# Expert loop on one core: a down product placed inside the next gate/up product, and gate rows ahead of the gather copy

## The chip, the cores and the metric

One NeuronCore of a Trainium2 chip runs the whole kernel. The metric is device time in microseconds of one execution, of which the hardware profiler's span is a little less. TensorE multiplies, ScalarE and VectorE work on rows, GpSimd issues the indirect DMAs (gather of rows, adding of rows to memory), SyncE loads weights. Each engine works through its own program and meets the others at semaphores.

## What is computed

One step of a two-layer model on 640 tokens of width 1024 (512 latent, 128 context). Layer 0 mixes with latent attention, layer 1 with neighbourhood attention. Behind each stands a mixture of 16 experts of which every token takes two, and that is where the change lies:

```python
def grouped_moe(h, w_router, router_bias, w_gate, w_up, w_down):
    ...
    gates = jnp.sum(jax.nn.one_hot(top_e, N_EXPERTS, dtype=jnp.float32) * w_sel[..., None], axis=1)
    act = jax.nn.silu(jnp.einsum('td,edf->tef', t, w_gate)) * jnp.einsum('td,edf->tef', t, w_up)
    act = act * gates.astype(act.dtype)[..., None]
    return jnp.einsum('tef,efd->td', act, w_down).reshape(shp)
...
        xc = xc + g_f_c * grouped_moe(hc, w_router, router_bias, moe_w_gate[layer], moe_w_up[layer], moe_w_down[layer])
        xs = xs + g_f_s * grouped_moe(hs, w_router, router_bias, moe_w_gate[layer], moe_w_up[layer], moe_w_down[layer])
```

The vector `g_f` (the gate row) is one for context tokens and another for latent tokens. After layer 1 a last RMS norm gives the outputs.

## The kernel before

The expert stage works on tiles of 128 token rows that belong to one expert. The first 15 tiles (`STAT`) have fixed experts and are written out; the rest, whose number depends on the routing, run in a loop of `trips` passes with two tiles each. Tiles are numbered from 0 here: 0 to 14 are static, a loop of one pass has the gate/up products of tiles 15 and 16 and the down products of tiles 14 and 15, and the down product of tile 16 stands behind the loop.

A tile goes this way. GpSimd gathers its 128 rows. TensorE transposes them (`rows_T`, 8 transposes at L758 into banks 3 and 4), ScalarE and VectorE each copy half of the result (L1566, L2113) to `gatT`. TensorE runs the gate/up product (`gateup`, L1166) in KD = 8 steps into bank 0. ScalarE takes the sigmoid (L1572), VectorE makes silu times up times the expert's weight (`acts`: L1663, then L2122). TensorE transposes that (`acts_T`, two transposes at L758), VectorE copies it (L2127), TensorE runs the down product (`down`, L1183, four matmuls of 512 columns into banks 1 and 2). VectorE multiplies the two banks with the gate rows (`y_out`, two L1663), and GpSimd adds the rows to memory with an indirect DMA (L698, tensor `xrows`). Two such adds may meet in one row of memory, so each waits until the one before has landed.

The gate rows stand in one buffer, `grow`. `gate_rows` (L2132 to L2137) fills it for one tile by picking, row by row, the context or the latent vector: two short instructions and two over 1024 columns. It has to stand after the `y_out` that reads the old content. Counts of the semaphore `e_gr` order the two; `base` is its count at the loop's start.

`down` also waits (`e_yd`) until `y_out` has read the banks for the tile before. The order on each engine is the order in which the code is written. The listing has the functions and loops that the diff touches. When the passes are over, ScalarE waits for all adds and loads the residual back from memory (L1595), and the next stage starts from it.

Of the kernel before, what the change touches and what calls it, by code (L numbers as in the profile page):

```python
# [56 lines left out]
STAT = E - 1  # L57
# [59 lines left out]
def build(nc, a, o):  # L117

    with ExitStack() as ctx:
# [54 lines left out]
        def bank(b, n=512, at=0):  # L174
            return PS[:, b * 512 + at:b * 512 + at + n]
# [41 lines left out]
        last = big(1568, 26).rearrange("p (x n) -> p x n", x=2)  # L217
# [534 lines left out]
        def _(pe):  # L752
# [313 lines left out]
            for w in range(NW + 2):  # L1066
                if w < NW:
                    p, i = divmod(w, NT)
# [82 lines left out]
            def moe(l):  # L1151
                trips = None
# [4 lines left out]
                        ins = transpose(bank(3, P, c * P), gat[par][:, c * P:(c + 1) * P])  # L1157
                    ins.then_inc(e_tr[l], 1)

                def gateup(b, w_in_, w_ready, rows_ready):  # L1160
                    pe.wait_ge(w_in_, w_ready)
                    pe.wait_ge(e_ta[l], rows_ready)
                    pe.wait_ge(e_td[l], rows_ready)
                    w = GU[b].rearrange("p (k n) -> p k n", k=KD)
                    for k in range(KD):
                        ins = pe.matmul(bank(0), gatT[:, k, :], w[:, k, :], start=(k == 0), stop=(k == KD - 1))  # L1166
                    ins.then_inc(e_gu[l], 1)

# [17 lines left out]
                for n in range(STAT):  # L1186
# [5 lines left out]
                    if n:  # L1192
                        b = (n - 1) % 4
# [3 lines left out]
                trips = pe.value_load(rtx[0:1, 31:32], min_val=1, max_val=5)  # L1197
                with pe.Fori(0, trips) as i:
                    rows_T(1, i * 16 + 16 * 8)
                    for j in range(2):  # L1200

                        gateup(j, e_gw[l][j], i * 16 + 16, i * 2 + (STAT + 1 + j))
                        if j == 0:
                            rows_T(j, i * 16 + 16 * 8)
                        down(2 + j, e_dw[l][j], i * 16 + 16, i * 2 + (STAT + j), i * 2 + (STAT - 1 + j))
                        acts_T(i * 2 + (STAT + 1 + j))
                down(2, e_dw[l][0], trips * 16 + 16, trips * 2 + STAT, None, 3)
                pe.wait_ge(e_dn[l], trips * 2 + STAT)

# [444 lines left out]
        def _(dve):  # L1654
# [455 lines left out]
            def moe(l):  # L2110
# [38 lines left out]
                for n in range(STAT):  # L2149
# [7 lines left out]
                    acts_T(n + 1)  # L2157
                    if n < STAT - 1:
                        gate_rows(tok_at[:, n:n + 1], 3 * n + 1, 3 * n + 2)
                base = 3 * (STAT - 1)  # L2160
                trips = dve.value_load(rtx[0:1, 31:32], min_val=1, max_val=5)
                with dve.Fori(0, trips) as i:
                    rows_T(i * 2 + (STAT + 1))
                    dve.wait_ge(e_gr[l], i * 8 + base)
                    gate_rows(last[:, 0, 0:1], i * 8 + (base + 1), i * 8 + (base + 2))
                    for j in range(2):
                        at = 1 + j
                        acts(last[:, 1, at:at + 1], i * 2 + (STAT + 1 + j), i * 2 + (STAT + j))
                        if j == 0:
                            rows_T(i * 2 + (STAT + 2))  # L2170
                        acts_T(i * 2 + (STAT + 1 + j))
                        y_out(i * 2 + (STAT + j), i * 8 + (base + 3 + 3 * j), j, i * 16 + 16 * 7)
                        if j == 0:
                            gate_rows(last[:, 0, at:at + 1], i * 8 + (base + 4), i * 8 + (base + 5))
                    dve.wait_ge(e_gr[l], i * 8 + (base + 6))
                    dve.tensor_copy(moved, last[:, :, 2:13]).then_inc(e_gr[l], 1)
                    dve.wait_ge(e_gr[l], i * 8 + (base + 7))
                    dve.tensor_copy(last[:, :, 0:11], moved).then_inc(e_gr[l], 1)
                dve.wait_ge(e_gr[l], trips * 8 + base)
                gate_rows(last[:, 0, 0:1], trips * 8 + (base + 1), trips * 8 + (base + 2))  # L2180
                y_out(trips * 2 + STAT, trips * 8 + (base + 3), 0, trips * 16 + 16 * 7, 3)

            f_stage(0)
            moe(0)
# [133 lines left out]
```

## Time and profile before

| | us |
|---|---|
| median of 3 runs | 1364.23 |
| lowest, highest | 1360.12, 1364.32 |
| the profiled execution, its own time | 1358.21 |
| its span | 1356.2 |
| TensorE busy in the span | 1232.8 |
| VectorE busy in the span | 581.4 |

The span is what the engines' rows cover; the time of the same execution is 2 us longer. The rows use the engines' short names: PE is TensorE's matmul side, DVE VectorE, ACT ScalarE, POOL GpSimd. An fp32 matmul is recorded as two, so the eight steps of a gate/up product are 16 records and the four matmuls of a down product 8. TensorE is busy nearly everywhere, but at the end of each expert stage there is a stretch in which nothing but DMAs of `xrows` and the reload run.

### The profile page before, as it was taken

What the parts mean: (1) busy time and instruction counts of PE and PEld (TensorE: products, weight loads), DVE (VectorE), ACT (ScalarE), POOL (GpSimd) and SP (SyncE); (2) the same over time, 40 slices, a digit from 0 to 9 for tenths busy, and PEclk for the clock granted to TensorE, in tenths of its full rate; (3) what the DMA queues carried; (4) which work ended last, traced back from release to release, by engine and by line L of the source; (5) the groups of instructions that cost most, each with busy time, mean ns of one, the idle gap of its engine ahead of it and who ended that gap; (6) DMA issues with size and microseconds to landing.
All of it is one profiled execution on the core that took longest, in us unless ns stands there. A gap on an engine that the chain in (4) does not pass through costs nothing.

```text
span 1356.2 us, 19957 instructions
## 1 busy us (share of the span) xinstructions
PE 1232.8 (91%) x7783; PEld 712.6 (53%) x7783; DVE 581.4 (43%) x1494; ACT 331.4 (24%) x783; POOL 235.4 (17%) x298
## 2 busy tenths in 40 slices
PE   4999899999999999998949999998889998999991
PEld 3665466666645644444424455555775455444440
DVE  5221355555535764443431000003774566444443
ACT  4121344444412300000122000003773330000012
POOL 7121400100100011232220100104221001221231
PEclk9999999999999999999979999999999999999996
DMA  9413211321574389999680443244214435999966
GB/s 385 169 40 135 113 64 64 113 77 64 225 266 156 137 295 385 385 387 371 170 267 33 181 177 125 72 175 166 72 49 180 199 121 228 384 386 376 342 159 205
DMA packets 45452, 267.87 MB, mean 198 GB/s; under 512 B 6980, under 2 KB 13460, under 8 KB 31520
## 3 DMA queue, kind: packets, MB, share of 16 engines
q1 hardware_dynamic: 22672, 192.85, 36.4%
q0 software_dynamic: 16928, 52.77, 14.3%
q10 hardware_dynamic: 5760, 20.97, 4.0%
q8 instruction: 63, 1.03, 0.3%
q14 instruction: 29, 0.24, 0.1%
HBM read 230.19 MB, written 34.81 MB: 195 GB/s over the span
## 4 chain that ended last, share of the span: by engine, by line
PE 71%; DMA 15%; DVE 6%; ACT 4%; issue 4%; DVEq 0%; ACTq 0%; POOLq 0%; SPq 0%; POOL 0%
PE PS L893 13%; DMA xrows<-big,info 12%; PE PS L1256 10%; PE PS L1118 10%; PE PS L1166 9%; PE PS L1021 4%; PE PS L1183 4%; PE PS L758 4%; PE PS L1061 3%; PE PS L764 3%; PE PS L780 3%; DMA xrows<-big 3%; PE PS L980 2%; PE PS L1318 1%; DVE big L1663 1%
## 5 line engine op out<-in xcount | busy, mean ns | idle before, releaser
L1118 PE MATMUL PS<-weights,ht 128*128 128x512 f32 x320 | 142.3, 596 | 1.7 <-DVE ht L1663 0.9
L1256 PE MATMUL PS<-ht,weights 128*128 128x128 f32 (+1 forms) x512 | 140.2, 434 | 1.5 <-PE PS L780 0.9
L758 PE MATMUL PS<-const,big 128*128 128x128 f32 (+2 forms) x611 | 89.6, 283 | 36.6 <-DVE big L2196 17.5
L893 PE MATMUL PS<-weights,ht 128*128 128x336 f32 (+1 forms) x320 | 117.8, 526 | 2.6 <-ACT ht L1442 1.7
L758 PEld LDWEIGHTS PS<-const,big 128*128 128x128 f32 (+2 forms) x611 | 74.0, 144 | 82.6 <-issue 56.8
L1166 PE MATMUL PS<-big 128*128 128x512 f32 x256 | 113.0, 594 | 3.4 <-DVE big L2113 3.4
L1256 PEld LDWEIGHTS PS<-ht,weights 128*128 128x128 f32 x512 | 77.8, 191 | 64.1 <-issue 64.1
L1118 PEld LDWEIGHTS PS<-weights,ht 128*128 128x128 f32 x320 | 59.0, 190 | 69.1 <-issue 69.1
L1572 ACT ACTIVATE big<-PS 128x256 f32<-128x256 f32 x34 | 13.0, 383 | 325.4 <-PE PS L1166 325.4
L893 PEld LDWEIGHTS PS<-weights,ht 128*128 128x128 f32 x320 | 60.8, 193 | 54.2 <-issue 40.7
L698 POOL DMA_INDIRECT xrows<-big,info x28 | 47.8, 1707 | 221.1 <-DMA xrows<-big,info 213.5
L1166 PE MATMUL PS<-weights,big 128*128 128x512 f32 x192 | 84.4, 592 | 0.0
L1663 DVE TENSOR_TENSOR big<-PS,big 128x512 f32<-128x512 f32 (+1 forms) x70 | 44.2, 673 | 90.9 <-DMA xrows<-big,info 46.3
L576 POOL DMA_DIRECT2D modrows<-modrow x32 | 18.7, 586 | 367.6 <-DVE modrow L1663 256.0
L1166 PEld LDWEIGHTS PS<-big 128*128 128x128 f32 x256 | 47.4, 190 | 57.8 <-issue 54.5
L1524 ACT ACTIVATE rows<-PS,stats 128x640 f32<-128x640 f32 (+1 forms) x80 | 56.6, 708 | 81.4 <-issue 58.0
L1890 DVE TENSOR_REDUCE stats<-PS 128x1 f32<-128x640 f32 (+1 forms) x80 | 56.9, 718 | 36.4 <-PE PS L1024 34.2
L1021 PE MATMUL PS<-big 96*128 96x512 f32 x128 | 67.8, 611 | 2.7 <-PE PS L780 1.3
L1183 PE MATMUL PS<-rows,big 128*128 128x512 f32 x144 | 65.0, 594 | 1.0 <-DVE big L2127 1.0
L893 PE MATMUL PS<-weights,rows 128*128 128x384 f32 (+1 forms) x168 | 61.0, 519 | 0.8 <-PE PS L893 0.6
L1663 DVE TENSOR_TENSOR big<-big,PS 128x256 f32<-128x256 f32 x34 | 14.3, 420 | 102.4 <-ACT big L1572 102.3
L1183 PE MATMUL PS<-weights,big 128*128 128x512 f32 x128 | 57.6, 592 | 0.0
(250 smaller groups left out, 1759.6 us busy)
## 6 DMA issues: line engine op xcount, KB each, us to landing
weights<-in_ada SPq DMA_DIRECT2D x22, 2048.0 KB, 8.4
big<-in_gu SPq DMA_DIRECT2D x16, 2048.0 KB, 17.0
weights<-in_gu SPq DMA_DIRECT2D x12, 2048.0 KB, 21.8
rows<-in_down SPq DMA_DIRECT2D x18, 1024.0 KB, 12.8
weights<-in_down SPq DMA_DIRECT2D x16, 1024.0 KB, 17.4
ht<-in_gu SPq DMA_DIRECT2D x6, 2048.0 KB, 22.1
weights<-in_qkv SPq DMA_DIRECT2D x6, 2048.0 KB, 9.8
weights<-in_wo SPq DMA_DIRECT2D x4, 2048.0 KB, 7.9
```

What stands on the lines that cost most here:

```text
L698: pool.indirect_dma_start(xD[l], bass.IndirectOffsetOnAxis(ap=token.bitcast(U32), axis=0), yb[par], None, compute_op=ALU.add).then_inc(e_y ...
L758: return pe.transpose(dst, src, const[0:n, C_ID:C_ID + n])
L764: ins = pe.transpose(dst[:, at + 512 * r:at + 512 * r + 64], src[rows], const[rows, C_ID + 64 * r:C_ID + 64 * r + 64])
L893: ins = pe.matmul(bank(4 + u % 2, n), lhs(k), rhs(k), start=(k == 0), stop=(k == ks - 1))
L1021: pe.matmul(bank(2 * par), lhs, kTh[h % 4][0:QD, 0:512], start=True, stop=True)
L1118: ins = pe.matmul(bank(4 + j), OT[:, k, t * P:(t + 1) * P], w[j][:, k, :], start=(k == 0), stop=(k == KD - 1))
L1166: ins = pe.matmul(bank(0), gatT[:, k, :], w[:, k, :], start=(k == 0), stop=(k == KD - 1))
L1183: ins = pe.matmul(bank(out + n), actT[:, k, :], w[:, k, n * 512:(n + 1) * 512], start=(k == 0), stop=(k == 1))
L1256: ins = pe.matmul(bank(bb, n1 - n0), w[:, k, m * P:(m + 1) * P], hT[:, k, n0:n1], start=(k == 0), stop=(k == KD - 1))
L1524: act.activation(dst, src, ACT.Exp, scale=sign, bias=st[:, 100 + at:101 + at], accum_out=st[:, 104 + at:105 + at]).then_inc(a_ex, 1)
L1663: return dve.tensor_tensor(dst, x, y, op)
L1890: dve.tensor_reduce(st[:, at:at + 1], bank(2 * par, n), AXX, ALU.max, negate=True).then_inc(a_mx, 1)
```

## The change

TensorE: inside the pass, the down product of tile 15 moves from behind the gate/up product of tile 16 into it, after two of its eight steps. VectorE: the gate rows of tile 14 move from inside the loop to ahead of it, which puts them before the copy of tile 15's transposed rows; the gate rows of tile 15, `y_out` of tile 15 and the gate rows of tile 16 now all stand before `acts` of tile 16. Behind the loop only `y_out` of tile 16 is left. No instruction with work is added or removed.

```diff
-                def gateup(b, w_in_, w_ready, rows_ready):
+                def gateup(b, w_in_, w_ready, rows_ready, between=None):
...
                     for k in range(KD):
+                        if k == 2 and between is not None:
+                            between()
...
                     rows_T(1, i * 16 + 16 * 8)
-                    for j in range(2):
-
-                        gateup(j, e_gw[l][j], i * 16 + 16, i * 2 + (STAT + 1 + j))
-                        if j == 0:
-                            rows_T(j, i * 16 + 16 * 8)
-                        down(2 + j, e_dw[l][j], i * 16 + 16, i * 2 + (STAT + j), i * 2 + (STAT - 1 + j))
-                        acts_T(i * 2 + (STAT + 1 + j))
+                    gateup(0, e_gw[l][0], i * 16 + 16, i * 2 + (STAT + 1))
+                    rows_T(0, i * 16 + 16 * 8)
+                    down(2, e_dw[l][0], i * 16 + 16, i * 2 + STAT, i * 2 + (STAT - 1))
+                    acts_T(i * 2 + (STAT + 1))
+                    gateup(1, e_gw[l][1], i * 16 + 16, i * 2 + (STAT + 2),
+                           lambda: down(3, e_dw[l][1], i * 16 + 16, i * 2 + (STAT + 1), i * 2 + STAT))
+                    acts_T(i * 2 + (STAT + 2))
...
-                base = 3 * (STAT - 1)
+                base = 3 * STAT
+                gate_rows(last[:, 0, 0:1], base - 2, base - 1)
                 trips = dve.value_load(rtx[0:1, 31:32], min_val=1, max_val=5)
                 with dve.Fori(0, trips) as i:
                     rows_T(i * 2 + (STAT + 1))
                     dve.wait_ge(e_gr[l], i * 8 + base)
-                    gate_rows(last[:, 0, 0:1], i * 8 + (base + 1), i * 8 + (base + 2))
-                    for j in range(2):
-                        at = 1 + j
-                        acts(last[:, 1, at:at + 1], i * 2 + (STAT + 1 + j), i * 2 + (STAT + j))
-                        if j == 0:
-                            rows_T(i * 2 + (STAT + 2))
-                        acts_T(i * 2 + (STAT + 1 + j))
-                        y_out(i * 2 + (STAT + j), i * 8 + (base + 3 + 3 * j), j, i * 16 + 16 * 7)
-                        if j == 0:
-                            gate_rows(last[:, 0, at:at + 1], i * 8 + (base + 4), i * 8 + (base + 5))
+                    acts(last[:, 1, 1:2], i * 2 + (STAT + 1), i * 2 + STAT)
+                    rows_T(i * 2 + (STAT + 2))
+                    acts_T(i * 2 + (STAT + 1))
+                    y_out(i * 2 + STAT, i * 8 + base, 0, i * 16 + 16 * 7)
+                    gate_rows(last[:, 0, 1:2], i * 8 + (base + 1), i * 8 + (base + 2))
+                    y_out(i * 2 + (STAT + 1), i * 8 + (base + 3), 1, i * 16 + 16 * 7)
+                    gate_rows(last[:, 0, 2:3], i * 8 + (base + 4), i * 8 + (base + 5))
+                    acts(last[:, 1, 2:3], i * 2 + (STAT + 2), i * 2 + (STAT + 1))
+                    acts_T(i * 2 + (STAT + 2))
...
-                dve.wait_ge(e_gr[l], trips * 8 + base)
-                gate_rows(last[:, 0, 0:1], trips * 8 + (base + 1), trips * 8 + (base + 2))
-                y_out(trips * 2 + STAT, trips * 8 + (base + 3), 0, trips * 16 + 16 * 7, 3)
+                y_out(trips * 2 + STAT, trips * 8 + base, 0, trips * 16 + 16 * 7, 3)
```

TensorE, layer 0, second half of the pass, before: gate/up of tile 16 (L1166, eight steps), the down product of tile 15 (L1183), the two transposes of tile 16's activations (L758).

```order
L1166 MATMUL PS<-big 128x512 [waits moe0_rowsT_dve,moe0_rowsT_act]
L1166 MATMUL PS<-big 128x512 x7
L1183 MATMUL PS<-rows,big 128x512 [waits moe0_y_rows,moe0_actsT_sbuf,moe0_down_in1]
L1183 MATMUL PS<-rows,big 128x512 x3
L758 MATMUL PS<-const,big 128x128 [waits moe0_acts]
```

The same place now; the file is two lines longer from here on, so L1168 is gate/up and L1185 down.

```order
L1168 MATMUL PS<-big 128x512 [waits moe0_rowsT_dve,moe0_rowsT_act]
L1168 MATMUL PS<-big 128x512
L1185 MATMUL PS<-rows,big 128x512 [waits moe0_y_rows,moe0_actsT_sbuf,moe0_down_in1]
L1185 MATMUL PS<-rows,big 128x512 x3
L1168 MATMUL PS<-big 128x512 x6
L758 MATMUL PS<-const,big 128x128 [waits moe0_acts]
```

The down product with its wait for `y_out` (`moe0_y_rows`) has two gate/up steps ahead of it instead of eight.

VectorE, layer 0, the way into the loop, before: the copy of tile 14's activations (L2127), entry into the loop, the copy of tile 15's rows (L2113), the gate rows (L2132 to L2137).

```order
L2127 COPY big<-PS 128x256 [waits moe0_actsT]
L2161 TENSOR_LOAD tiles
L2161 ISA x2
L2162 UNCONDITIONAL_BRANCH
L2162 ISA
L2113 COPY big<-PS 128x512 [waits moe0_rowsT]
L2164 ISA
L2132 TENSOR_SCALAR big<-big 128x1 [waits moe0_gate_rows]
L2133 TENSOR_SCALAR big<-big 128x1
L2134 REGISTER_ALU
L2135 TENSOR_SCALAR big<-rows,big 128x1024 [waits moe0_gate_rows]
```

The same place now, two lines further down in the file.

```order
L2129 COPY big<-PS 128x256 [waits moe0_actsT]
L2134 TENSOR_SCALAR big<-big 128x1
L2135 TENSOR_SCALAR big<-big 128x1
L2137 TENSOR_SCALAR big<-rows,big 128x1024 [waits moe0_gate_rows]
L2139 SCALAR_TENSOR_TENSOR big<-rows,big 128x1024 [waits moe0_gate_rows]
L2164 TENSOR_LOAD tiles
L2164 ISA x2
L2165 UNCONDITIONAL_BRANCH
L2165 ISA
L2115 COPY big<-PS 128x512 [waits moe0_rowsT]
```

All four gate-row instructions now stand ahead of the copy on which the gate/up product of tile 15 waits.

VectorE, layer 0, the second half of the pass before: `acts` of tile 16 (L1663, L2122), its copy (L2127), then `y_out` of tile 15 (L1663 twice).

```order
L1663 TENSOR_TENSOR big<-big,PS 128x256 [waits moe0_sigmoid]
L2122 SCALAR_TENSOR_TENSOR big<-big,PS 128x256 [waits moe0_actsT,moe0_silu]
L2127 COPY big<-PS 128x256 [waits moe0_actsT]
L2141 REGISTER_ALU [waits moe0_down]
L1663 TENSOR_TENSOR big<-PS,big 128x512 [waits moe0_y_stored1,moe0_gate_rows]
L1663 TENSOR_TENSOR big<-PS,big 128x512
```

The same place now: `y_out` of tile 15 (L1665 twice), the gate rows of tile 16, then its activations and copy.

```order
L1665 TENSOR_TENSOR big<-PS,big 128x512 [waits moe0_y_stored1,moe0_gate_rows]
L1665 TENSOR_TENSOR big<-PS,big 128x512
L2134 TENSOR_SCALAR big<-big 128x1
L2135 TENSOR_SCALAR big<-big 128x1
L2136 REGISTER_ALU
L2137 TENSOR_SCALAR big<-rows,big 128x1024 [waits moe0_gate_rows]
L2138 REGISTER_ALU
L2139 SCALAR_TENSOR_TENSOR big<-rows,big 128x1024 [waits moe0_gate_rows]
L1665 TENSOR_TENSOR big<-big,PS 128x256 [waits moe0_sigmoid]
L2124 SCALAR_TENSOR_TENSOR big<-big,PS 128x256 [waits moe0_actsT,moe0_silu]
L2129 COPY big<-PS 128x256 [waits moe0_actsT]
```

The row multiplication of tile 15, the only one that waits for `moe0_y_stored1` here, stood behind tile 16's activations and stands ahead of them now.

## Rows read from the trace of the kernel before

**Rows 1.** Page, part 5, ScalarE: line, operation, count, busy us, idle before, releaser
```profile
L1572 ACT ACTIVATE big<-PS 128x256 f32<-128x256 f32 x34 | 13.0, 383 | 325.4 <-PE PS L1166 325.4
```

**Rows 2.** Chain that ended last, layer 0: start us, us, what
```profile
668.97 10.75 DMA xrows<-big
...
680.49 6.55 DMA xrows<-big
...
687.81 6.15 DMA xrows<-big
```

**Rows 3.** The same chain, layer 1
```profile
1326.27 6.55 DMA xrows<-big
...
1333.58 5.99 DMA xrows<-big
```

**Rows 4.** TensorE in order of time, layer 0: start, us, instructions, idle before
```profile
654.65 7.10 PE L1166 MATMUL PS<-big 128*128 128x512 f32 x16 [1.59 <-DVE big L2113]
```

**Rows 5.** TensorE in order of time, layer 1
```profile
1301.65 7.10 PE L1166 MATMUL PS<-big 128*128 128x512 f32 x16 [1.31 <-DVE big L2113]
...
1313.12 7.03 PE L1166 MATMUL PS<-big 128*128 128x512 f32 x16
1319.98 3.60 PE L1183 MATMUL PS<-rows,big 128*128 128x512 f32 x8
1323.42 0.38 PE L758 MATMUL PS<-const,big 128*128 128x128 f32 x2
1324.32 3.70 PE L1183 MATMUL PS<-rows,big 128*128 128x512 f32 x8 [0.52 <-DVE big L2127]
```

**Rows 6.** VectorE in order of time, layer 1: start, us, instructions
```profile
1300.82 0.68 DVE L2113 COPY big<-PS 128x512 f32<-128x512 f32 x1
...
1313.66 1.28 DVE L1663 TENSOR_TENSOR big<-PS,big 128x512 f32<-128x512 f32 x2
1314.85 0.15 DVE L2132 TENSOR_SCALAR big<-big 128x1 f32<-128x1 uint32 x1
...
1315.88 1.28 DVE L2137 SCALAR_TENSOR_TENSOR big<-rows,big 128x1024 f32<-128x1024 f32 x1
...
1321.06 0.48 DVE L2122 SCALAR_TENSOR_TENSOR big<-big,PS 128x256 f32<-128x256 f32 x1
...
1324.18 1.28 DVE L1663 TENSOR_TENSOR big<-PS,big 128x512 f32<-128x512 f32 x2
...
1328.31 1.29 DVE L1663 TENSOR_TENSOR big<-PS,big 128x512 f32<-128x512 f32 x2
```

**Rows 7.** VectorE in order of time, layer 0: rows of tiles 14 and 16
```profile
666.66 1.28 DVE L1663 TENSOR_TENSOR big<-PS,big 128x512 f32<-128x512 f32 x2
...
681.31 1.29 DVE L1663 TENSOR_TENSOR big<-PS,big 128x512 f32<-128x512 f32 x2
```

**Rows 8.** GpSimd in order of time, layer 1: tile 14's add
```profile
1315.75 1.62 POOL L698 DMA_INDIRECT xrows<-big  x1 [2.62 <-DVE big L1663]
```

**Rows 9.** DMA issues of tile 14's add, layer 0, then layer 1: count, us to landing
```profile
xrows<-big POOLq DMA_INDIRECT x1, 10.8
...
xrows<-big POOLq DMA_INDIRECT x1, 6.3
```

**Rows 10.** Stretches: us, busy (count) of PE PEld DVE ACT POOL, PEclk, DMA
```profile
36.00:38.00 2.00, 0.36 (x2) 0.30 (x2) 1.90 (x7) 1.47 (x3) 1.35 (x3) 1.00 1.53 447
38.00:40.00 2.00, 2.00 (x6) 1.30 (x5) 1.23 (x5) 0.00 (x0) 0.00 (x0) 0.63 0.44 160
40.00:42.00 2.00, 2.00 (x5) 1.12 (x5) 0.00 (x0) 0.00 (x0) 0.00 (x0) 0.52 1.01 385
...
462.00:464.00 2.00, 1.02 (x9) 0.91 (x8) 0.71 (x4) 1.07 (x2) 0.00 (x0) 1.00 1.00 346
464.00:466.00 2.00, 1.45 (x20) 1.20 (x21) 0.00 (x0) 0.47 (x3) 0.00 (x0) 0.79 0.46 186
...
634.00:637.00 3.00, 0.82 (x3) 0.09 (x2) 2.93 (x6) 0.38 (x1) 2.70 (x2) 1.00 1.06 451
```

## The prediction, with its working

> **What bounds the kernel now.** First, how often the edited loop runs. The sigmoid of L1572 follows every gate/up product and ran 34 times [rows 1]; 15 static tiles in each of two layers make 30, two more per pass make 34, so the loop at L1198 makes one pass per layer. The edit touches only the last tiles of each expert stage, and the chain of work that ended last decides there. I number tiles from 0: 14 is the last static one, 15 and 16 belong to the pass. In layer 0 the chain is nothing but the adds of rows to memory, each waiting for the one before to land: tile 14's add at 668.97, tile 15's at 680.49, tile 16's at 687.81, and then the reload of the residual [rows 2]. In layer 1 it is matmuls until tile 15's down product, then VectorE's rows, tile 15's add at 1326.27, tile 16's at 1333.58 and the reload [rows 3]. TensorE's rows show what is late for whom [rows 4, 5], VectorE's what its own pieces cost [rows 6, 7], GpSimd's the adds [rows 8].
>
> **Part 1: gate rows of tile 14 ahead of the gather copy.** This is the part that costs. Before, VectorE copied tile 14's activations, then, at 1300.82, half of tile 15's transposed rows, and TensorE began the gate/up product at 1301.65; the gate rows came after the copy [rows 5, 6]. Now the four gate-row instructions stand first. Their price is read from the same four in the pass: from 1314.85 to 1315.88 + 1.28 = 1317.16, which is 2.31 us [rows 6]; I take 2.25, because the end of one instruction overlaps the start of the next by some 0.09 (1313.66 + 1.28 = 1314.94 lies behind 1314.85). The bounds are 2.2 and 2.4. Nothing hides it: TensorE sits idle there already, 1.31 us in layer 1 and 1.59 in layer 0 [rows 4, 5]. The gap grows to 3.56 and 3.84 us (the idle shown plus 2.25), and everything on TensorE behind it starts 2.25 later. Reading the trip count and entering the loop stay hidden, since VectorE's sequencer does it while the last gate-row instruction runs 1.28 us.
>
> **Part 2: tile 15's down product between steps 2 and 3 of tile 16's gate/up.** A gate/up product of eight steps takes 1319.98 - 1313.12 = 6.86 us, so two steps take 1.72 [rows 5]. The down product needs tile 14's rows out of its banks: they end at 1313.66 + 1.28 = 1314.94 [rows 6], 1.82 after that gate/up began. So TensorE stalls some 0.1, and 0.2 with the release; bounds 0 and 0.4. The other waits (weights, tile 15's activations) are over by then. The down product takes 1323.42 - 1319.98 = 3.44 [rows 5]. Tile 16's gate/up thus ends 3.44 + 0.2 later than by part 1 alone. The gain is on the other side: tile 15's rows can be multiplied from about 1320.9 (1313.12 + 2.25 + 1.72 + 0.2 + 3.44 = 1320.73, plus a release) instead of 1324.18 [rows 6]. Its gate rows are done at about 1319.4 (1317.16 + 2.25), so they do not hold it.
>
> What the edit gives up: before, tile 16's sigmoid, products and VectorE work (from 1320.15 to 1321.54) lay beside tile 15's down product. Now nothing is left for TensorE to do there. From the end of gate/up, the activations need 1.4 us (1321.06 + 0.48 against 1320.15), the transposes, copy and release 0.9 (1323.42 to 1324.32), the last down product 3.70, the rows 1.29 + 0.04 [rows 5, 6]; with 0.05 for one more release that is 7.38.
>
> **Layer 1 added up.** Gate/up of tile 16 ends at 1320.15 + 2.25 + 3.44 + 0.2 = 1326.04; tile 16's rows at 1333.42, against 1328.31 + 1.29 = 1329.60 [rows 6]. Tile 14's add starts 2.25 later, 1318.00 [rows 8], and lands 6.3 later, 1324.3 [rows 9]. Tile 15's add is then ready at 1324.3 + 0.76 = 1325.06, where 0.76 is the distance of tile 16's add, 1333.58, from the landing before it, 1326.27 + 6.55 = 1332.82 [rows 3]; that is 1.2 earlier than 1326.27. It lands after 6.55, at 1331.6. Tile 16's add could start at 1332.4 by that. But its rows come only at 1333.42, and from the end of rows to an add is 0.81 (1314.94 to 1315.75), so it starts at 1334.23 against 1333.58: **+0.65**. The gain of 1.2 is lost because the work given up in part 2 lies on the path of the last tile.
>
> **Layer 0 added up.** Tile 14's add was ready when both GpSimd and VectorE were: rows ended at 666.66 + 1.28 = 667.94 [rows 7]. With +2.25 they end at 670.19 and the add starts at 671.00 against 668.97: +2.03. Its landing (10.8 us, beside two weight loads [rows 9]) keeps its length, since the loads are released by tile 14's down product, which moves too. Tile 15's rows being earlier is worth nothing here, for its add waited for the landing anyway. Tile 16's rows move from 681.31 + 1.29 = 682.60 by 3.82 to 686.4, ahead of the landing of tile 15's add (680.49 + 6.55 + 2.03 = 689.07 [rows 2]): hidden, with 2.6 spare. **+2.03**, and the reload and layer 1 follow it. Parts 1 and 2 make **+2.7**.
>
> **Part 3: the clock.** The longer gap does more. Granted clock in this trace fell not only after long silence. It fell from 1.00 to 0.63 and 0.52 in the stretches from 38 us, where TensorE was fully busy, after a stretch with 0.36 us of work in 2. It fell also in the stretch from 464, behind one with 1.02 in 2. It stayed at 1.00 from 634 to 637, where TensorE was idle for all but 0.82 of 3 us [rows 10]. A stretch of 2 us with mean clock c spent 4 x (1 - c) us at half clock, so the dip from 38 us holds 4 x 0.37 + 4 x 0.48 = 3.4 us of it (1.2 instead of 2.4 GHz), so it costs up to 1.7 us of matmul work. Gaps of 3.56 and 3.84 have next to no work in them and are longer than the one that did no harm, so I expect one dip in each layer, behind the gap. If it begins before the gap ends, part falls on idle time: bounds 0 and 1.7 each, I take 1.2. In layer 0 it delays tile 14's add, in layer 1 tile 16's rows; both are on the path. **+2.4**.
>
> The Trainium skill, page "TensorE: Matmul & The Clock Gate", section "Terms", puts the penalty of a throttled stretch at its length times one minus the clock ratio. By it the 3.4 us dip would cost an estimated 1.7 us, and a sum that takes it whole in both layers gives +6.1 rather than +5.1. The trace bears out the ratio (0.50 in the fall from 40 us), not that all of it must land on matmuls.
>
> **Sum.** 2.03 + 0.65 + 2.4 = +5.1 us. Made against the profiled execution's own 1358.21 it gives 1363.3; that execution is 6 us below the median of the runs, 1364.23, so as a median I say **1369.3**. A measurement of this kernel tells 0.3% (4.1 us) from no change.
>
> **The rivals.**
> (a) No dip (faster than forecast, not slower by the bound): both gaps pass like the one from 634. For it: that one left the clock alone. Against: the falls at 38 and 465 us came without any such gap. +2.7, 1366.9: within 0.3%.
> (b) One dip only, in either layer, if the chance of a dip behind such a gap is well short of one: +2.7 + 1.2 to 1.7 = about +4.1, 1368.3, at the edge between the two verdicts.
> (c) A third dip in layer 1, behind the new idle of 1.4 + 0.5 us around tile 16's transposes: the last down product then takes up to 1.7 more, +6.8, 1371.
> (d) Layer 0's add escapes the weight loads. It took 10.8 beside them and its twin in layer 1 took 6.3 [rows 9]. It now starts 0.2 earlier relative to them. If that, or a slower gate/up, parted them, up to 4.5 come back: 2.7 - 4.5 = -1.8, 1362.4, and faster only if layer 1's path also came out at its -1.2.
> (e) The down product inside the accumulation costs nothing more and tile 16's rows hide: then layer 1 gives -1.2 instead of +0.65. That needs 1.8 us of slack that [rows 6] don't show. I give it no more than the low end.
>
> **Numbers.** Forecast (dips in both) 0.48; (a) 0.18; (b) 0.22; (c) 0.07; (d) with (e) 0.05. The low end is (d), 1362; the high end is 1364.23 + 2.7 + 3 x 1.7 = 1372.0, with 0.4 for the stall and gate-row bounds. Slower by over 0.3%: most of the forecast (0.42), (c), and a part of (b), 0.55 in all. Faster by over 0.3% needs (d) and (e) together and a little more: 0.02. Within: 0.43.
>
> **What the changed profile would show.** Right: TensorE's idle before tile 15's gate/up near 3.6 and 3.8 us, with granted clock 0.5 behind it; its two steps, 8 down matmuls and the rest of gate/up in a row; tile 15's rows starting about 3 us behind tile 14's add, not 8, in both layers; layer 1's last add waiting for VectorE, not for a landing; the reloads about 3.3 us later in layer 0 and 5.1 in layer 1. Wrong: clock 1.0 behind the gaps (part 3), a last add of layer 1 that still waits for a landing (the sum of layer 1), or tile 14's add landing in other than about 11 us in layer 0.

## The result, and the profile after

The change makes the kernel slower. Over 13 runs each the median went from 1363.24 us (1358.28 to 1367.42) to 1370.55 us (1361.31 to 1375.73), a ratio of 1.0049 with a 95% interval of 1.0031 to 1.0067, about +6.7 us. The forecast was +5.1 us and 1369.3.

The profiled execution of the change took 1373.26 us, its span 1371.4. It is 2.7 us above its own median, where the one of before was 5.0 us below its own, so the two traces lie 15 us apart and the kernels only about 7. To compare traces I use a distance inside each of them, the **tail** of an expert stage: from the start of tile 13's rows on VectorE to the reload of the residual. Both ends can be read in every trace, and all that the change touches lies between.

| | tail, layer 0 | tail, layer 1 |
|---|---|---|
| before | 694.11 - 652.28 = 41.83 | 1339.67 - 1299.28 = 40.39 |
| change | 702.59 - 655.54 = 47.05 | 1354.97 - 1309.90 = 45.07 |
| difference | +5.22 | +4.68 |

The two tails add up to +9.9 us where the ratio gives +6.7, so the profiled execution of the change has something in it that not every execution has. Another 5.3 us of the two spans' difference lies outside the tails, in work that the change doesn't touch (655.54 against 652.28 ahead of layer 0's tail, and 2.1 between the tails). Part of it is that the clock was lower at the start of the kernel, where the program is the same. The change, then before (columns as in [rows 10]; the clock is the third number from the right):

```profile
18.00:26.00 8.00, 5.13 (x33) 4.33 (x36) 5.84 (x7) 3.68 (x8) 7.90 (x6) 0.68 1.00 426
...
42.00:50.00 8.00, 8.00 (x25) 5.14 (x24) 0.15 (x1) 0.45 (x1) 2.68 (x5) 0.82 0.43 164
```

```profile
18.00:26.00 8.00, 5.29 (x54) 4.70 (x57) 5.72 (x7) 3.80 (x9) 7.90 (x6) 0.79 0.98 420
...
42.00:50.00 8.00, 8.00 (x30) 5.41 (x29) 0.51 (x1) 0.45 (x1) 2.72 (x5) 1.00 0.80 304
```

TensorE in layer 0, then in layer 1, in order of time (start, us, instructions, idle before). They answer to [rows 4] and [rows 5]; L1168 is gate/up, L1185 down.

```profile
655.34 1.26 PE L758 MATMUL PS<-const,big 128*128 128x128 f32 x10
661.41 9.40 PE L1168 MATMUL PS<-big 128*128 128x512 f32 x16 [4.81 <-DVE big L2115]
```

```profile
1314.95 8.61 PE L1168 MATMUL PS<-big 128*128 128x512 f32 x16 [4.00 <-DVE big L2115]
...
1327.93 1.88 PE L1168 MATMUL PS<-big 128*128 128x512 f32 x4
1329.90 3.67 PE L1185 MATMUL PS<-rows,big 128*128 128x512 f32 x8
1333.40 5.31 PE L1168 MATMUL PS<-big 128*128 128x512 f32 x12
1340.16 0.44 PE L758 MATMUL PS<-const,big 128*128 128x128 f32 x2 [1.45 <-DVE big L2124]
1341.12 5.40 PE L1185 MATMUL PS<-rows,big 128*128 128x512 f32 x8 [0.52 <-DVE big L2129]
```

Three things are to be seen. The gap ahead of tile 15's gate/up grew from 1.59 and 1.31 us to 4.81 and 4.00. The product behind it took 9.40 and 8.61 us instead of 7.10, and in layer 1 the last down product took 5.40 instead of 3.70, though they are the same matmuls. And TensorE waits 1.45 us for tile 16's activations, which it did not before.

The stretches around the gaps in the same profile show a lower clock where the matmuls were long.

```profile
656.00:658.00 2.00, 0.60 (x6) 0.36 (x4) 1.97 (x6) 0.60 (x1) 1.22 (x1) 1.00 0.46 33
658.00:660.00 2.00, 0.00 (x0) 0.00 (x0) 1.36 (x2) 0.00 (x0) 0.00 (x0) 0.80 0.74 119
660.00:662.00 2.00, 0.59 (x1) 0.50 (x2) 0.69 (x1) 0.00 (x0) 0.00 (x0) 0.50 0.58 115
662.00:664.00 2.00, 2.00 (x3) 0.67 (x2) 0.00 (x0) 0.00 (x0) 1.24 (x1) 0.50 0.00 0
664.00:666.00 2.00, 2.00 (x4) 0.86 (x3) 0.00 (x0) 0.00 (x0) 0.33 (x1) 0.50 0.65 70
666.00:668.00 2.00, 2.00 (x6) 0.88 (x5) 0.00 (x0) 0.00 (x0) 0.00 (x0) 0.99 1.02 199
...
1314.00:1316.00 2.00, 1.04 (x2) 0.56 (x3) 0.69 (x1) 0.00 (x0) 0.00 (x0) 0.64 0.37 72
1316.00:1318.00 2.00, 2.00 (x4) 0.95 (x3) 0.00 (x0) 0.00 (x0) 1.78 (x2) 0.50 0.00 0
```

The clock falls during the gap in layer 0 and at its end in layer 1; I call such a fall a **dip**. While it is at 0.50 (1.2 instead of 2.4 GHz), 3 or 4 matmul records touch a stretch of 2 us, where 6 do at full clock. The last down product of layer 1 ran at 0.50 as well:

```profile
1342.00:1344.00 2.00, 2.00 (x4) 0.70 (x3) 0.00 (x0) 0.00 (x0) 0.00 (x0) 0.50 1.02 297
1344.00:1346.00 2.00, 2.00 (x5) 0.84 (x3) 0.00 (x0) 0.00 (x0) 0.00 (x0) 0.68 0.14 57
```

Last, GpSimd's adds of tiles 14, 15 and 16 in layer 1 (start, us, idle before and what ended it), which answer to [rows 3, 8].

```profile
1330.56 1.62 POOL L698 DMA_INDIRECT xrows<-big  x1 [7.35 <-DVE big L1665]
...
1337.54 1.55 POOL L698 DMA_INDIRECT xrows<-big  x1 [4.05 <-DMA xrows<-big]
...
1348.89 1.55 POOL L698 DMA_INDIRECT xrows<-big  x1 [8.49 <-DVE big L1665]
```

Tile 15's add follows tile 14's after 6.98 us, bound by the landing (before: 10.52, bound by VectorE). So the change brings tile 15's add forward as intended. But the last add now waits 8.49 us for VectorE's rows of tile 16, where it waited for a landing before. It follows tile 15's by 11.35 us instead of 7.31 (1.70 of it is the slow last down product): what was won at tile 15 is lost at tile 16.

### The profile page after: what moved, and what is told of

Same layout as the page of the kernel before. It is cut to its first block, busy times and chain, and to the rows that moved or that the text cites. A ratio compares the mean times of both kernels' runs of the same rounds, so it can differ in the third digit from the quotient of the medians.

```text
span 1371.4 us, 19955 instructions
## 1 busy us (share of the span) xinstructions
PE 1244.3 (91%) x7783; PEld 717.6 (52%) x7783; DVE 581.7 (42%) x1494; ACT 331.5 (24%) x783; POOL 233.3 (17%) x298
## 4 chain that ended last, share of the span: by engine, by line
PE 73%; DMA 12%; DVE 7%; ACT 4%; issue 3%; DVEq 0%; POOL 0%; ACTq 0%; POOLq 0%; SPq 0%
PE PS L893 13%; PE PS L1258 10%; PE PS L1118 10%; PE PS L1168 10%; DMA xrows<-big,info 8%; PE PS L1185 5%; PE PS L1021 4%; PE PS L758 4%; PE PS L780 3%; PE PS L1061 3%; PE PS L764 3%; DMA xrows<-big 2%; DVE big L1665 2%; PE PS L980 2%; PE PS L1320 1%
## 5 line engine op out<-in xcount | busy, mean ns | idle before, releaser
L1168 PE MATMUL PS<-big 128*128 128x512 f32 x256 | 117.1, 610 | 9.3 <-DVE big L2115 9.3
L758 PE MATMUL PS<-const,big 128*128 128x128 f32 (+2 forms) x611 | 90.0, 284 | 37.2 <-DVE big L2196 14.9
L758 PEld LDWEIGHTS PS<-const,big 128*128 128x128 f32 (+2 forms) x611 | 73.9, 144 | 83.8 <-issue 53.6
L1665 DVE TENSOR_TENSOR big<-PS,big 128x512 f32<-128x512 f32 (+1 forms) x70 | 44.2, 672 | 103.0 <-PE PS L1185 59.1
L1168 PE MATMUL PS<-weights,big 128*128 128x512 f32 x192 | 84.4, 592 | 0.0
L1168 PEld LDWEIGHTS PS<-big 128*128 128x128 f32 x256 | 48.9, 196 | 66.0 <-issue 66.0
L1185 PE MATMUL PS<-rows,big 128*128 128x512 f32 x144 | 66.8, 608 | 1.2 <-DVE big L2129 1.0
L1665 DVE TENSOR_TENSOR big<-big,PS 128x256 f32<-128x256 f32 x34 | 14.3, 420 | 108.4 <-ACT big L1574 108.4
L1185 PE MATMUL PS<-weights,big 128*128 128x512 f32 x128 | 57.6, 592 | 0.0
```

Source lines behind the costliest of these rows:

```text
L758: return pe.transpose(dst, src, const[0:n, C_ID:C_ID + n])
L1185: ins = pe.matmul(bank(out + n), actT[:, k, :], w[:, k, n * 512:(n + 1) * 512], start=(k == 0), stop=(k == 1))
L1665: return dve.tensor_tensor(dst, x, y, op)
```

## The experiments

In what follows **part 1** is the move of tile 14's gate rows ahead of the copy, and **part 2** is the down product inside the gate/up product with tile 15's rows ahead of tile 16's activations.

Theory: the loss is part 1, by the later start and by the dips of TensorE's clock behind the longer gap; part 2 gives a little in layer 1, less than it could, because it uncovers tile 16's activations. Rivals: the down product inside the accumulation costs by itself; the low clock is a symptom and the order alone costs.

Tails and sizes of all runs in us, from the one profile of each (gap = TensorE's idle before tile 15's gate/up, "left" where it was filled with other matmuls; each cell layer 0 / layer 1; the last column from all executions, 6 to 13 but for e5, with the 95% interval):

| | gap | gate/up of tile 15 | last down | tail | time against before |
|---|---|---|---|---|---|
| before | 1.59 / 1.31 | 7.10 / 7.10 | 3.70 / 3.70 | 41.83 / 40.39 | 1 |
| change | 4.81 / 4.00 | 9.40 / 8.61 | 3.70 / 5.40 | 47.05 / 45.07 | 1.0049 (1.0031 to 1.0067) |
| e1 part 2 alone | 1.31 / 1.31 | 7.11 / 7.10 | 5.40 / 3.70 | 41.20 / 39.08 | 1.0001 (0.9988 to 1.0015) |
| e2 part 1 alone | 4.71 / 4.03 | 9.61 / 8.55 | 3.70 / 3.70 | 47.00 / 43.79 | 1.0063 (1.0038 to 1.0089) |
| e3 change, first gap busy | 1.43 / 0.60 left | 7.11 / 7.11 | 3.70 / 3.70 | 43.59 / 41.82 | 1.0022 (1.0005 to 1.0039) |
| e4 change, both gaps busy | 1.06 / 0.61 left | 7.11 / 7.10 | 3.70 / 3.70 | 43.24 / 41.72 | 1.0022 (1.0004 to 1.0040) |
| e5 trip count first | 3.54 / 3.54 | 8.80 / 8.80 | 3.70 / 5.40 | 45.48 / 44.82 | 1372.79 us, one run |
| e6 part 1, gap busy | 0.42 / 0.57 left | 7.11 / 7.10 | 3.70 / 3.70 | 43.96 / 42.45 | 1.0013 (0.9995 to 1.0032) |
| e7 part 2, after 4 steps | 1.31 / 1.31 | 7.10 / 7.11 | 3.70 / 3.70 | 41.44 / 38.81 | 0.9990 (0.9968 to 1.0012) |
| e8 part 2, two halves | 1.75 / 1.31 | 7.10 / 7.11 | 3.70 / 3.70 | 43.08 / 37.91 | 0.9975 (0.9955 to 0.9994) |

### e1: part 2 alone

TensorE's code is that of the change. On VectorE tile 14's gate rows go back behind the copy of tile 15's rows, and tile 16's go behind the loop:

```diff
-                gate_rows(last[:, 0, 0:1], base - 2, base - 1)
...
                     rows_T(i * 2 + (STAT + 1))
                     dve.wait_ge(e_gr[l], i * 8 + base)
+                    gate_rows(last[:, 0, 0:1], i * 8 + (base + 1), i * 8 + (base + 2))
...
-                    gate_rows(last[:, 0, 2:3], i * 8 + (base + 4), i * 8 + (base + 5))
...
-                y_out(trips * 2 + STAT, trips * 8 + base, 0, trips * 16 + 16 * 7, 3)
+                dve.wait_ge(e_gr[l], trips * 8 + base)
+                gate_rows(last[:, 0, 0:1], trips * 8 + (base + 1), trips * 8 + (base + 2))
+                y_out(trips * 2 + STAT, trips * 8 + (base + 3), 0, trips * 16 + 16 * 7, 3)
```

> Part 2 alone: tile 15's down product inside tile 16's gate/up and its rows ahead of tile 16's activations, but tile 14's gate rows stay behind the gather copy. I measure the tail of an expert stage from the start of the rows of tile 13 on VectorE to the reload of the residual: 41.8 us in layer 0 and 40.4 in layer 1 before, 47.1 and 45.1 after. Theory (the gate rows ahead of the copy and the clock dips behind the longer gap carry the loss): gap before tile 15's gate/up back at 1.3 to 1.6 us, clock 1.0 there, layer 0 tail 41.8, layer 1 tail 38.8 to 39.5 (tile 15's add starts 3.5 us earlier, the last one 1.6 earlier), or up to 1.7 more if the last down product meets a dip. Time -2 to 0 us. Rival (the down product inside the accumulation, or the activations it uncovers, cost by themselves): layer 1 tail 42 or more, time +2 us or more.

Measured: tails 41.20 and 39.08, time 1.0001. The rival falls: the down product inside the accumulation costs nothing that shows, and layer 1's tail is 1.3 us shorter with it. The time can't confirm so small a gain: its interval reaches from -1.6 to +2.0 us. TensorE in layer 1 and GpSimd's adds there:

```profile
1302.04 7.10 PE L1168 MATMUL PS<-big 128*128 128x512 f32 x16 [1.31 <-DVE big L2115]
...
1325.74 0.44 PE L758 MATMUL PS<-const,big 128*128 128x128 f32 x2 [1.45 <-DVE big L2124]
1326.69 3.70 PE L1185 MATMUL PS<-rows,big 128*128 128x512 f32 x8 [0.52 <-DVE big L2129]
```

```profile
1323.00 1.55 POOL L698 DMA_INDIRECT xrows<-big  x1 [3.94 <-DMA xrows<-big]
...
1332.77 1.55 POOL L698 DMA_INDIRECT xrows<-big  x1 [6.90 <-DVE big L1665]
```

The gap is 1.31 and the product 7.10 again. The last add still waits for VectorE's rows of tile 16, 6.90 us; the 1.45 us of uncovered activations lie ahead of these rows. In layer 0 of this execution the last down product ran into a dip (5.40 us), and the tail there was none the longer, since the last add waited for tile 15's landing anyway.

### e2: part 1 alone

The order of before on TensorE; on VectorE only tile 14's gate rows move ahead of the loop (tile 15's rows stay behind tile 16's activations; tile 16's gate rows stand at the end of the pass instead of just behind it).

```diff
+                gate_rows(last[:, 0, 0:1], base - 2, base - 1)
                 trips = dve.value_load(rtx[0:1, 31:32], min_val=1, max_val=5)
...
                     acts_T(i * 2 + (STAT + 2))
+                    y_out(i * 2 + (STAT + 1), i * 8 + (base + 3), 1, i * 16 + 16 * 7)
+                    gate_rows(last[:, 0, 2:3], i * 8 + (base + 4), i * 8 + (base + 5))
```

> Part 1 alone: tile 14's gate rows ahead of the gather copy, all else in the order of before. Theory: gap before tile 15's gate/up 4.0 us in layer 1 and 4.8 in layer 0 and a dip to half clock behind each; layer 0 tail 44.6 to 47.1, layer 1 tail 43.1 to 44.8 (here tile 15's rows stay late, so the 2.7 us of the gap and up to 1.7 of the dip pass on whole). Time +5 to +8 us, as much as the whole change. Rival (part 2 carries the loss): tails within 0.5 us of 41.8 and 40.4 plus at most 2.3, clock 1.0, time +0 to +3.

Measured: tails 47.00 and 43.79, time 1.0063 (1.0038 to 1.0089), +8.6 us and no better than the whole change. Both gaps again have a long product behind them, layer 0 first:

```profile
661.03 9.61 PE L1166 MATMUL PS<-big 128*128 128x512 f32 x16 [4.71 <-DVE big L2113]
...
1315.11 8.55 PE L1166 MATMUL PS<-big 128*128 128x512 f32 x16 [4.03 <-DVE big L2113]
```

Part 1 by itself is enough for the whole loss.

### e3 and e4: the change with TensorE kept busy

Here TensorE does matmuls on constants into bank 7 while it would wait; nothing reads their result. The rest is the change.

```diff
+                def keep_busy(n):
+                    for _ in range(n):
+                        pe.matmul(bank(7), ident, const[:, 0:512], start=True, stop=True)
...
                     rows_T(1, i * 16 + 16 * 8)
+                    keep_busy(4)
                     gateup(0, e_gw[l][0], i * 16 + 16, i * 2 + (STAT + 1))
```

> The whole change, and TensorE does four matmuls of 512 columns on constants into an unused bank (3.5 us) between the transposes of tile 15's rows and its gate/up product, so it isn't idle while it waits. Nothing reads them. Theory (clock dips cost about 1.5 to 2.3 us each in both layers): clock 1.0 behind the gap, gate/up of tile 15 7.1 us instead of 9.4 and 8.6; layer 0 tail about 44.7, layer 1 tail 41.5, 1.7 more if the last down product still meets a dip. Time about 3 to 4 us less than the change, +2.5 to +4.5 against before. Rival (the granted clock is a symptom and the order alone costs): tails stay at 47 and 45, time +6.7.

Measured: TensorE in layer 1, and the granted clock over the same place in layer 0 and layer 1.

```profile
1305.91 3.60 PE L1162 MATMUL PS<-const 128*128 128x512 f32 x8
1310.11 7.11 PE L1172 MATMUL PS<-big 128*128 128x512 f32 x16 [0.60 <-DVE big L2120]
```

```profile
658.00:662.00 4.00, 2.57 (x6) 0.87 (x5) 2.73 (x3) 0.00 (x0) 0.86 (x1) 1.00 0.69 108
662.00:666.00 4.00, 4.00 (x11) 1.81 (x10) 0.00 (x0) 0.00 (x0) 1.57 (x1) 1.00 0.14 30
...
1309.00:1313.00 4.00, 3.40 (x9) 1.44 (x8) 0.69 (x1) 0.00 (x0) 1.35 (x2) 1.00 0.26 51
```

More work on TensorE made the kernel faster than the change: the clock stays at 1.00, the product is back at 7.11 us, the tails fall by 3.5 and 3.3 us, and the ratio goes from 1.0049 to 1.0022. In layer 1 the start of the product stands 5.09 us behind the start of tile 13's rows (1310.11 - 1305.02), as late as in the change (5.05); only the clock differs, behind the gap and on the last down product. In layer 0 the start was 1.0 us earlier than in the change (4.86 us behind tile 13's rows instead of 5.87), so of the 3.5 us there only 2.3 are the clock. The intervals of the two ratios overlap, and the step between them, 3.7 us, is just clear of noise; e2 and e6 below make the same comparison with more room. The clock averaged over all executions, and not the profiled one alone, goes the same way: 0.977 in the 13 of the change, 0.980 in the 12 of e3 (0.978 before). So the dips are a cause and not a symptom. What is left of the loss, +1.8 and +1.4 us in the tails, is the later start less what part 2 gives back.

e4 adds one such matmul behind tile 16's gate/up:

```diff
                            lambda: down(3, e_dw[l][1], i * 16 + 16, i * 2 + (STAT + 1), i * 2 + STAT))
+                    keep_busy(1)
                     acts_T(i * 2 + (STAT + 2))
```

> As the run before, and one more matmul of 512 columns (0.9 us) behind tile 16's gate/up product, where TensorE waits 1.45 us for the activations. Theory: no dip on the last down product, which takes 3.7 us in every execution instead of 5.4 in the profile of the change; layer 1 tail 41.5; time equal to the run before or up to 1.7 us less. Rival (that dip was chance of one execution): no difference.

Measured: the last down product at 3.70 us in both layers, but so it was in e3; tails are 0.35 and 0.10 us shorter and the ratio is the same. This run doesn't tell whether the filling in the second gap does anything. Over all profiles whose second gap was 1.45 us and not filled (the change, e1, e3, e5, e7: ten gaps), the last down product took 5.40 us in three. So a dip there comes at some times and not at others.

### e5: the trip count read ahead of the gate rows

```diff
+                trips = dve.value_load(rtx[0:1, 31:32], min_val=1, max_val=5)
                 gate_rows(last[:, 0, 0:1], base - 2, base - 1)
-                trips = dve.value_load(rtx[0:1, 31:32], min_val=1, max_val=5)
```

> The whole change with the reading of the trip count moved ahead of tile 14's gate rows on VectorE. In the change the copy of tile 15's rows started 1.18 us (layer 0) and 0.38 us (layer 1) after the last gate-row instruction ended, where I had said nothing would show. Theory (reading the count and entering the loop are not covered by that instruction's 1.28 us): the copy starts within 0.1 us of its end in layer 1, gap 4.0 down to about 3.6; layer 0 likewise, 0 to 0.5. Rival (it is the loop's entry, a jump to code not yet at hand, and not the count): unchanged, 0.38 and more.

VectorE around the loop's entry, layer 0: first the change, then e5.

```profile
658.11 1.28 DVE L2139 SCALAR_TENSOR_TENSOR big<-rows,big 128x1024 f32<-128x1024 f32 x1
660.57 0.69 DVE L2115 COPY big<-PS 128x512 f32<-128x512 f32 x1 [1.18 <-issue]
```

```profile
659.73 1.28 DVE L2139 SCALAR_TENSOR_TENSOR big<-rows,big 128x1024 f32<-128x1024 f32 x1
660.93 0.69 DVE L2115 COPY big<-PS 128x512 f32<-128x512 f32 x1
```

The copy now starts while the last gate-row instruction ends, in both layers, and the gap is 3.54 twice. In the five profiles with the gate rows ahead of the count (the change, e2, e3, e4, e6) the copy never started without idle before it: 0.16 or 0.17 us in layer 0 and 0.37 to 0.41 in layer 1, and 1.18 once, in layer 0 of the change. So the place of the count's reading is what showed, by one profile with two entries; why it was 1.18 that once stays open. A gap of 3.54 us still brings the dip:

```profile
661.76 8.80 PE L1168 MATMUL PS<-big 128*128 128x512 f32 x16 [3.54 <-DVE big L2115]
```

Here the clock fell only after the product had begun, and stayed low for 4 x (0.35 + 0.50 + 0.01) = 3.4 us (clock 0.65, 0.50 and 0.99 in the stretches from 662, 664 and 666). The product took 8.80 - 7.10 = 1.70 us more. The other layer's product took 8.80 us as well. The time is that of a single execution, too few to compare.

### e6: part 1 alone, gap kept busy

As e2, with the four matmuls of e3 in the gap.

```diff
                     rows_T(1, i * 16 + 16 * 8)
+                    keep_busy(4)
```

> Part 1 alone (as the second run) with TensorE kept busy in the gap by four unread matmuls on constants. It prices the later start by itself, without dips and without part 2. Theory: gate/up of tile 15 7.1 us; start of the rows of tile 13 to the reload: layer 0 41.8 + 2.3 = 44.1, here as in the second run nothing hides the 2.7 of layer 1: 43.1 less the dip it had there (43.8 - 1.45) = 42.4 to 43.1. Time +4 to +5 us against before, 3 to 4 less than the second run. Rival (busy work in the gap helps by something other than the clock, or costs by itself): gate/up of tile 15 not at 7.1, or time like the second run.

Measured: tails 43.96 and 42.45, gate/up 7.11 and 7.10. Layer 1:

```profile
1311.26 7.10 PE L1170 MATMUL PS<-big 128*128 128x512 f32 x16 [0.57 <-DVE big L2118]
```

Against before the later start costs 2.1 us in either layer; against e2 the tails are 3.0 and 1.3 us shorter, 4.4 together. The product starts as late as there (4.85 and 5.06 us behind tile 13's rows, 4.85 and 5.09 in e2) and is 2.5 and 1.45 us shorter, so it is again the clock that differs. The time, 1.0013 (0.9995 to 1.0032), is +1.8 us, less than the +4 to +5 expected and than the +4.2 of the tails, though its interval reaches to +4.4. It is 0.5%, some 6.8 us, under e2, more than the 3 to 4 expected and clear of noise. The clock averaged over all executions is 0.974 in the 6 of e2 and 0.980 in the 12 here. So the sign of the clock's cost is sure, and its size is not: 3.7 us from e3, 4.4 to 6.8 from this pair.

### e7: the down product after four steps

Part 2 alone, one number changed.

```diff
-                        if k == 2 and between is not None:
+                        if k == 4 and between is not None:
```

> Part 2 alone with the down product after four of the eight gate/up steps instead of two. Theory: the stall before the down product (0.09 us and the release, TensorE's steps 1.88 us instead of 1.72) goes, so the last add of layer 1 comes 0.1 to 0.2 us earlier; tile 15's rows come 1.7 later but still before tile 14's add has landed, so that costs nothing. Layer 1 tail 38.9 to 39.1, same time as the first run within 0.1%. Rival (tile 15's early rows are what shortens the tail): layer 1 tail grows by 1 us or more.

Measured: layer 1 tail 38.81, 0.27 under e1. The stall goes, and tile 15's rows being 1.4 us later (21.06 instead of 19.67 us after tile 13's) costs nothing, since tile 15's add waits for tile 14's to land. So nothing is gained by having tile 15's rows earlier than that landing. The time, 0.9990 (0.9968 to 1.0012), can't tell this from e1 or from before.

### e8: gate columns, down product, up columns

From e1. Tile 16's product runs in two halves of 256 columns, the first into bank 7 with a semaphore of its own, on which the sigmoid waits; VectorE's second product waits for the up half.

```diff
-                    gateup(1, e_gw[l][1], i * 16 + 16, i * 2 + (STAT + 2),
+                    halves(1, e_gw[l][1], i * 16 + 16, i * 2 + (STAT + 2),
                            lambda: down(3, e_dw[l][1], i * 16 + 16, i * 2 + (STAT + 1), i * 2 + STAT))
...
+                    for k in range(KD):
+                        ins = pe.matmul(bank(7, DE), gatT[:, k, :], w[:, k, 0:DE], start=(k == 0), stop=(k == KD - 1))
+                    ins.then_inc(e_gh[l], 1)
+                    between()
+                    for k in range(KD):
+                        ins = pe.matmul(bank(0, DE, DE), gatT[:, k, :], w[:, k, DE:2 * DE], start=(k == 0), stop=(k == KD - 1))
+                    ins.then_inc(e_gu[l], 1)
```

> Part 2 alone, and tile 16's product in two halves of 256 columns: the gate columns into another bank, then tile 15's down product, then the up columns. The sigmoid and the first product of tile 16 then lie beside TensorE's work. Theory (the 1.45 us in which TensorE waits for tile 16's activations lies on the path of layer 1's last add): that wait falls to about 0.6 us, the stall before the down product goes, layer 1 tail 38.0 to 38.4; layer 0 tail unchanged at 41.2 to 41.8, since there landings bound it. Time -1 to -3 us against before, at most 0.2%. Rival (the weight loads of 16 half-width steps cost more than they save, or another wait takes over): layer 1 tail 39 or more.

TensorE in layer 1 (L1178 the gate columns, L1199 down, L1182 the up columns):

```profile
1317.68 3.62 PE L1178 MATMUL PS<-big 128*128 128x256 f32 x16
1321.13 3.60 PE L1199 MATMUL PS<-rows,big 128*128 128x512 f32 x8
1324.57 3.62 PE L1182 MATMUL PS<-big 128*128 128x256 f32 x16
1328.81 0.44 PE L759 MATMUL PS<-const,big 128*128 128x128 f32 x2 [0.63 <-DVE big L2140]
```

The wait for the activations is 0.63 us instead of 1.45, the two halves take 3.62 us each, 7.24 where the whole took 7.03 [rows 5], and layer 1's tail is 37.91: 2.5 us under before and a little better than expected. The layer 0 tail of this execution, 43.08, lies above the 41.2 to 41.8 that I expected. The last two adds there stand 8.20 us apart, 7.32 before: tile 15's add took 7.44 us to land, where it took 6.55 before. TensorE's first gap was 1.75 us, with 0.34 us of idle on VectorE ahead of the copy though the gate rows stand behind it. One execution can't settle more. The time is 0.9975 (0.9955 to 0.9994), 3.4 us under before: less than the 0.3% that I took as the bound, though the interval doesn't reach 1, and clearly under the change. The two tails add up to only 1.2 us less than before, so this profile doesn't account for the rest.

## Why the prediction was right, step by step

**The direction and the mechanism held.** Forecast +5.1 us, measured about +6.7; dips in both layers was the likeliest case. Of the gaps ahead of tile 15's gate/up every one of 3.54 us or more (the change, e2, e5: six gaps) has a long product behind it, every filled one (e3, e4, e6: six) and every one of 1.3 to 1.8 (before, e1, e7, e8: eight) has none.

**Part 1, the later start.** I took 2.25 us and a gap of 3.56 and 3.84. The gate/up product of layer 1 starts 5.05 us behind tile 13's rows instead of 2.37, so it was 2.7; in layer 0 it was 3.5 in the change's profile and 2.5 in those of e2, e3, e4 and e6. The step that failed is that "reading the trip count and entering the loop stay hidden": they cost 0.38 us in layer 1 and 1.18 in layer 0 of the change's profile, and by e5 it was the count. I had taken VectorE's sequencer as running free beside the engine. My reading, which no run tests by itself: in the order of before it runs ahead of the engine there, while here the last gate-row instruction waits for the one before it and holds up what follows it in the program. It would not explain the 0.34 us of e8's layer 0, where the gate rows stand behind the copy.

**Part 2.** The stall before the down product was put at 0.2: two steps and the stall took 1329.90 - 1327.93 = 1.97 us against 1.72, so 0.25. Tile 15's add bound by the landing, the last add by VectorE: both as said. From the end of gate/up to the end of tile 16's rows I said 7.38. In e3, whose last product ran at full clock, gate/up ends at 1333.81 - 1.45 = 1332.36, and the rows end at 1338.69 + 1.29 = 1339.98: 7.6. Most of the difference is the release from TensorE's last matmul to VectorE: 1338.69 - 1334.76 - 3.70 = 0.23, for which I had taken 0.04, though [rows 5, 6] show 1328.31 - 1324.32 - 3.70 = 0.29.

**Layer 1 without dips** was +0.65; e3 and e4 show +1.43 and +1.33. Of the 0.7 to 0.8 more, 0.45 is the gap and 0.2 that release. **Layer 0 without dips** was +2.03; e3 and e4 show +1.76 and +1.41, e6 +2.13. In e3 tile 14's add stands 2.28 us later behind tile 13's rows than before (675.22 - 656.25 against 668.97 - 652.28), and the landings behind it were 0.5 shorter together; no term of mine gives that. The two layers together, +2.7 forecast, came to +3.2 and +2.7, and to 1.0022 or +3.0 us in time. That the sum is so near is in part luck, for layer 1 came out higher and layer 0 lower than I had them.

**Part 3, the clock**, is the term that was mis-sized: +2.4 forecast, 1.2 for each of two dips. From e3 to the change the ratio moves by 0.0027, 3.7 us, and the profile has 2.3 us in layer 0's product, 1.5 in layer 1's and 1.7 in the last down product. Two things made it larger. I let part of each dip fall on idle time, and less did than I thought: in layer 1 the clock fell at the end of the gap, and in e5 behind it, where a dip of 3.4 us cost its full 1.70. In layer 0 it did fall early, but stood low for 4 x (0.20 + 0.50 x 3 + 0.01) = 6.8 us, twice the length on which I had built my bound of 1.7; some 2.2 us of that lay in the gap, and the rest cost 2.3. And rival (c), the third dip behind the new idle around tile 16's transposes, which I gave 0.07, came in layer 1 of two of the three profiles with both parts and the second gap unfilled (the change and e5, not e3), and once more in layer 0 of e1. It should have had a larger share; its price of 1.7 was right. With it the forecast would have been +6.8 us, nearer to the measured +6.7 than +5.1 is. One profile of the change can't tell in how many executions it came.

The two dips behind the gaps cost 2.3 + 1.5 = 3.8 us in that profile, nearer to 2 x 1.7 than to 2 x 1.2. The rule that the prediction cited, in the Trainium skill's "TensorE: Matmul & The Clock Gate", section "Terms", puts the penalty at the throttled length times one minus the clock ratio; with whole dips it gave an estimate of +6.1. The trace agrees where the whole dip lies on matmuls (1.70 us for 3.4 in e5), and not where part of it falls on idle time (2.3 us for the 6.8 of layer 0, where the rule gives 3.4). The prediction read a clock of 0.50 from 40 us, where the row has 0.52; whole stretches at 0.50 stand only in the rows of this profile.

**The rivals.** (a), no dip, is what e3 and e4 build by hand: it would have been +3, not +6.7. (b), one dip only, didn't come in any profile with the gap unfilled (the change, e2, e5): each has both. (d) did not come: tile 14's add in layer 0 was followed by tile 15's after 689.63 - 677.83 = 11.80 us, against 11.52 before. (e) fell by the last add's wait for VectorE.

**The signs that I named.** Tile 15's rows started 3.18 and 3.20 us behind tile 14's add, as said (about 3), the clock stood at 0.50 behind both gaps, and layer 1's last add waited for VectorE. The gaps were 4.00 and 4.81 us where I said 3.6 and 3.8. The reloads, in tails, were 5.2 us later in layer 0 and 9.9 in layer 1, where I said 3.3 and 5.1: the 1.18 us, the long dip and the third dip are in that one execution.

## What to carry to other kernels

Moving work of another engine ahead of something that TensorE waits for costs its length and, if TensorE's gap grows as it did here (from 1.3 to 1.6 us to 3.5 and more), the clock as well; here the second cost was as large as the first or larger. Where such a gap can't be avoided, matmuls on constants into a free bank can keep the clock; in e3, e4 and e6 they did, and cost nothing that shows. And before a product is split to release one tile earlier, ask what it was covering: the gain at tile 15 was real and was in part lost again at tile 16, less so once the activations had other work beside them (e8).

## What the runs showed of the hardware

- Clock dips behind a gap of 3.54 to 4.81 us ahead of tile 15's gate/up: in six of six (the change, e2, e5). Behind a gap of 1.31 to 1.75 there: in none of eight (before, e1, e7, e8). Behind 1.45 us of waiting, two transposes and 0.52 more: in three of ten (the change, e1, e5; not e3, e7).
- A gate/up product of 8 steps behind a gap with a dip took 8.55 to 9.61 us instead of 7.10; four unread matmuls in the gap brought it back to 7.10 or 7.11 (e3, e4, e6).
- Reading a count into VectorE's registers behind the gate rows, whose last two instructions wait for a semaphore, went with 0.16 to 1.18 us of idle in ten loop entries of five profiles; ahead of them, with none in the two entries of e5.
- An indirect add of 128 rows of 4 KB to memory took 5.8 to 6.6 us to land in all profiles but two (7.0 in e2 and 7.4 in e8), and 10.8 to 11.0 for tile 14's in layer 0, which goes beside two weight loads.
- An fp32 product as two halves of 256 columns took 3.62 + 3.62 us (e8), as one of 512 columns 7.03 [rows 5].
